# First expert step's rows gathered inside the routing stage, and stores at four stage ends issued by other queues, joined or reordered, in a one-layer hybrid decoder

**Profiler page.** One profiled execution on the slowest core, in us unless ns is written; L12 is line 12 of the kernel. 1 busy time (PEld: TensorE's weight loads), 2 busy tenths in 40 slices (PEclk: granted clock), 3 DMA queues, 4 the chain that ended last, 5 costly groups with the idle time before them and its releaser, 6 DMA issues. The chain is left out here.

```text
span 2363.0 us, 29707 instructions
## 1 busy us (share of the span) xinstructions
PE 1977.9 (84%) x9088; PEld 1074.4 (45%) x9089; DVE 882.1 (37%) x1931; ACT 596.3 (25%) x1190; POOL 454.2 (19%) x815
## 2 busy tenths in 40 slices
PE   4699969863488769679998959999999999999966
PEld 1466656521176545436765633343333343433322
DVE  6110056499778453236445631111111111111107
ACT  2100013147487722142111101111111111111115
POOL 0220000134211111002331012222222222222210
PEclk8799988975597679889997979999999999999987
DMA  9700020001000055341260367979789888998767
GB/s 367 273 0 1 0 59 3 16 28 36 1 1 1 1 215 215 144 161 58 94 236 21 120 258 236 321 214 321 243 284 354 270 266 307 318 341 296 246 196 279
DMA packets 91744, 401.88 MB, mean 170 GB/s; under 512 B 25833, under 2 KB 32745, under 8 KB 62346
## 3 DMA queue, kind: packets, MB, share of 16 engines
q1 hardware_dynamic: 64578, 296.24, 33.3%
q0 software_dynamic: 25856, 100.18, 14.7%
q10 hardware_dynamic: 1232, 4.46, 0.5%
HBM read 355.41 MB, written 63.95 MB: 177 GB/s over the span
## 5 line engine op out<-in xcount | busy, mean ns | idle before, releaser
L3125 PE MATMUL psum<-wx,hT_x 128*64 128x512 f32 x2208 | 494.8, 600 | 34.7 <-DMA wx<-in_w_e 26.4
L3125 PEld LDWEIGHTS psum<-wx,hT_x 128*64 128x64 f32 x2208 | 183.6, 138 | 345.5 <-issue 345.5
L3051 DVE COPY hT_x<-psum 128x512 f32<-128x512 f32 x69 | 47.7, 692 | 555.8 <-PE psum L3112 555.8
L3167 PE MATMUL psum<-wx,hidT_x 128*64 128x512 f32 x1104 | 252.1, 599 | 1.3 <-ACT hidT_x L3068 1.3
L3068 ACT COPY hidT_x<-psum 128x256 f32<-128x256 f32 x69 | 25.7, 372 | 491.1 <-PE psum L3151 491.1
L2421 PE MATMUL psum<-wx 128*128 128x512 f32 (+1 forms) x288 | 130.9, 615 | 1.4 <-PEq L2099 1.4
L3167 PEld LDWEIGHTS psum<-wx,hidT_x 128*64 128x64 f32 x1104 | 73.2, 136 | 127.9 <-issue 118.2
L3102 DVE TENSOR_SCALAR y_x<-psum,slot_gate 128x512 f32<-128x512 f32 x69 | 51.8, 751 | 194.8 <-PE psum L3167 189.2
L3040 POOL DMA_INDIRECT scr_acc<-y_x,add_idx x69 | 110.6, 1602 | 37.9 <-issue 37.9
L2421 PEld LDWEIGHTS psum<-wx 128*128 128x128 f32 (+1 forms) x288 | 84.6, 297 | 43.3 <-issue 16.6
L3075 ACT ACTIVATE y_x<-psum,slot_gate 128x512 f32<-128x512 f32 x69 | 47.4, 687 | 222.3 <-PE psum L3167 215.9
(11 more groups left out here) (695 smaller groups left out, 3169.7 us busy)
## 6 DMA issues: line engine op xcount, KB each, us to landing
wx<-in_w_e SPq DMA_DIRECT2D x201, 1024.0 KB, 8.9
wa<-in_w_ada SPq DMA_DIRECT2D x8, 3072.0 KB, 13.1
xt<-in_x_prompt SPq DMA_DIRECT2D x16, 512.0 KB, 5.2
f<-scr_acc SPq DMA_DIRECT2D x16, 512.0 KB, 11.9
scr_acc<-zero SPq DMA_DIRECT2D x11, 512.0 KB, 16.2
wx<-in_w_out SPq DMA_DIRECT2D x2, 2048.0 KB, 12.2
scr_x<-x POOLq DMA_DIRECT2D x8, 512.0 KB, 3.1
scr_h<-h POOLq DMA_DIRECT2D x8, 512.0 KB, 3.8
```

The lines of the kernel that those rows point to most:

```text
L3051: copy(hT[:, par, 4 * half:4 * half + 4], psum[:, half, :].rearrange("p (k c) -> p k c", k=4)).then_inc(done, 1)
L3125: mm = pe.matmul(psum[at, 2 + par, :].rearrange("p (j f) -> p j f", j=2), hT[:, par, k, at], w13[:, :, k], start=(k == 0), stop=(k == KD - 1))
L3167: mm = pe.matmul(psum[at, 5 + c, :], hidT[:, k, at], w2[:, k, c * 512:(c + 1) * 512], start=(k == 0), stop=(k == 1))
```

**Timings so far.**

| what | value |
| --- | --- |
| median of 3 runs | 2362.04 us |
| profiled execution, its own time | 2364.76 us |
| its span | 2363.0 us |
| TensorE matmul busy | 1977.9 us (84%) |
| VectorE busy | 882.1 us (37%) |
| ScalarE busy | 596.3 us (25%) |
| GpSimd busy | 454.2 us (19%) |
| stores of `mod` issued from, to | 96.4 to 101.7 us |
| last stores of the scan stage issued from, to | 453.9 to 456.0 us |
| last stores of sample attention issued from, to | 1000.4 to 1005.8 us |
| last stores of the output projection issued from, to | 1255.5 to 1256.7 us |
| first and last transpose of an expert step's rows | 1409.6 and 2263.6 us |

**Reference program.**

```python
def _decoder_layer(x, c, p, past=None):
    mod = jax.nn.silu(c) @ p['w_ada'] + p['b_ada']
    sh1, sc1, g1, sh2, sc2, g2 = jnp.split(mod[:, None, :], 6, axis=-1)
    h = x * (1 + sc1) + sh1
    u, q, k, v, qi, ki, wi = _input_projection(h, p['w_in'])
    ...
    mixed = jnp.concatenate([_rms_norm(y_ssm, p['g_ssm_out']), _rms_norm(y_att, p['g_att_out'])],
                            axis=-1) @ p['w_out']
    x = _layer_norm(ALPHA * x + g1 * mixed, p['ln1_g'], p['ln1_b'])
    h = x * (1 + sc2) + sh2
    ffn = _moe_ffn(h.reshape(b * t, D_MODEL), ...)
    x = _layer_norm(ALPHA * x + g2 * ffn, p['ln2_g'], p['ln2_b'])

def _moe_ffn(h, w_router, b_router, w_e1, w_e3, w_e2, w_s1, w_s3, w_s2):
    aff = jax.nn.sigmoid((h @ w_router).astype(jnp.float32))
    _, eidx = lax.top_k(aff + b_router.astype(jnp.float32), TOP_K_EXPERTS)
    ...
    y = lax.map(expert_block, (slot_tok.reshape(n_blocks, MOE_BLOCK), block_e))
    y = y.reshape(n_slots, d) * slot_gate[:, None].astype(h.dtype)
    routed = jax.ops.segment_sum(y, slot_tok, num_segments=n_tok + 1)[:n_tok]
    return routed + _swiglu(h, w_s1, w_s3, w_s2)
```

**Modification.** The `mod` stores of the first stage go from SyncE's queue to ScalarE's. In the scan stage the store of `ys` goes ahead of the wait for the final states, whose four stores are split over SyncE and ScalarE. In sample attention the eight stores per sample (one per head) become one with three dimensions. In the output projection the stores of `x1` and `h2` go from GpSimd to SyncE; those of the last two tiles stand behind the loads of the shared expert and the stores of zeros in its program. In routing, GpSimd clears a new buffer `rows0` and, once `slot_tok` is written, gathers the rows of expert step 0 into it. The expert stage clears two buffers in place of three, gathers only steps 1 and 2 at its start and reads the pieces of `acc` behind these gathers; TensorE does the first up projection ahead of the transposes of step 1.

```diff
@@ -191,10 +191,6 @@
             sp.dma_start(w_next[:, :, C_QI:C_V], w_all[:, :, FROM_QI:C_KI]).then_inc(w_land[1], 16)
             sp.dma_start(w_next[:, :, C_V:C_KI], w_all[:, :, FROM_V:FROM_QI]).then_inc(w_land[1], 16)
             sp.dma_start(w_next[:, :, C_KI:], w_all[:, :, C_KI:]).then_inc(w_land[1], 16)
-            sp.wait_ge(mod_sb, LBANKS)
-            for l in range(LANES):
-                sp.dma_start(scr["mod"].rearrange("r (b l c) -> l r b c", l=LANES, c=512)[l],
-                             mod[32 * l:32 * l + NR]).then_inc(mod_out, 16)
 
         @block.gpsimd
         def _(pool):
@@ -221,6 +217,10 @@
             nc.scalar.activation(z["w4"][:], z["w2"][:], ACT.Sin).then_inc(z["sin_out"], 1)
             for g in range(4, XG):
                 read_x(g)
+            act.wait_ge(mod_sb, LBANKS)
+            for l in range(LANES):
+                act.dma_start(scr["mod"].rearrange("r (b l c) -> l r b c", l=LANES, c=512)[l],
+                              mod[32 * l:32 * l + NR]).then_inc(mod_out, 16)
 
         @block.vector
         def _(dve):
@@ -889,18 +889,21 @@
         block = ctx.enter_context(nc.Block())
         y = t["u"][:].rearrange("p g s j -> p (g s j)").rearrange("p (t x) -> p t x", t=LC)
 
+        def states_out(eng, i):
+            n = ("re", "im")[i]
+            eng.dma_start(o[n + "_prompt"][0, 0].rearrange("(m g) p -> m (g p)", g=2), hp_t[:, i]
+                          ).then_inc(fin_out, 16)
+            eng.dma_start(o[n + "_sample"][0].rearrange("b (m g) p -> (b m) (g p)", g=2), hf_t[:, i]
+                          ).then_inc(fin_out, 16)
+
         @block.sync
         def _(sp):
             for i, n in enumerate(("state_ssm_re", "state_ssm_im")):
                 sp.dma_start(h0[:, i], a[n][0].rearrange("b (m g) p -> (b m) (g p)", g=2)).then_inc(h0_land, 16)
-            sp.wait_ge(fin_read, 1)
-            for i, n in enumerate(("re", "im")):
-                sp.dma_start(o[n + "_prompt"][0, 0].rearrange("(m g) p -> m (g p)", g=2), hp_t[:, i]
-                             ).then_inc(fin_out, 16)
-                sp.dma_start(o[n + "_sample"][0].rearrange("b (m g) p -> (b m) (g p)", g=2), hf_t[:, i]
-                             ).then_inc(fin_out, 16)
             sp.wait_ge(ys_read, 8)
             sp.dma_start(scr["ys"].rearrange("(b t) c -> b t c", t=NT), ys).then_inc(fin_out, 16)
+            sp.wait_ge(fin_read, 1)
+            states_out(sp, 0)
             sp.wait_ge(fin_out, 80)
 
         @block.vector
@@ -993,6 +996,8 @@
                     last = nc.scalar.copy(out, psum[:, 2 + q % 4, j * P:(j + 1) * P].rearrange(
                         "p (t i) -> p t i", t=LC))
                 last.then_inc(y_act, 1)
+            act.wait_ge(fin_read, 1)
+            states_out(act, 1)
 
         @block.tensor
         def _(pe):
@@ -1887,11 +1892,10 @@
                 sp.wait_ge(o_made, s + 1)
                 for l in range(LN):
                     b = LN * s + l
-                    for h in range(HEADS):
-                        sp.dma_start(scr["os"][b * NT:(b + 1) * NT, h * HD:(h + 1) * HD],
-                                     os_[l * HT + h * NT:l * HT + (h + 1) * NT, s % 2]).then_inc(o_out[s % 2], 16)
+                    sp.dma_start(scr["os"][b * NT:(b + 1) * NT].rearrange("t (h d) -> h t d", h=HEADS),
+                                 os_[l * HT:(l + 1) * HT, s % 2]).then_inc(o_out[s % 2], 16)
             for i in range(2):
-                sp.wait_ge(o_out[i], 16 * HEADS * NB // 2)
+                sp.wait_ge(o_out[i], 16 * NB // 2)
 
         def read_group(eng, copy, g, done):
             kind, b, j = groups[g]
...
@@ -2306,6 +2310,13 @@
 
         @block.sync
         def _(sp):
+            def store(i):
+                r = rows_of(i)
+                sp.wait_ge(x1_made, 2 * i + 2)
+                sp.dma_start(scr["x1"][i * P:i * P + r], x1[0:r, i % 2]).then_inc(x1_out[i % 2], 16)
+                sp.wait_ge(h2_made, i + 1)
+                sp.dma_start(scr["h2"][i * P:i * P + r], h2[0:r, i % 2]).then_inc(h2_out[i % 2], 16)
+
             for i in range(NTL):
                 r = rows_of(i)
                 if i >= 2:
@@ -2313,6 +2324,8 @@
                 src = a["x_prompt"][0].rearrange("(c s) d -> s c d", s=LC)[i] if i < TILES else \
                     a["x_sample"].rearrange("b t d -> (b t) d")
                 sp.dma_start(xt[0:r, i % 2], src).then_inc(x_land[i % 2], 16)
+                if i >= 2:
+                    store(i - 2)
             load_shared(sp, a, w_next, shared_land)
 
             sp.wait_ge(zero_made, 1)
@@ -2321,8 +2334,13 @@
                 sp.dma_start(scr[name][TRASH:ACC], zero[:]).then_inc(z_out, 16)
             for i in range(ACC // P):
                 sp.dma_start(scr["acc"][ACC + i * P:ACC + (i + 1) * P], zero[:]).then_inc(z_out, 16)
+            store(NTL - 2)
+            store(NTL - 1)
             sp.wait_ge(z_out, 16 * (4 + ACC // P))
             sp.wait_ge(shared_land, 64)
+            for out in (x1_out, h2_out):
+                sp.wait_ge(out[0], 16 * 5)
+                sp.wait_ge(out[1], 16 * 4)
 
         @block.gpsimd
         def _(pool):
@@ -2336,14 +2354,6 @@
                 nc.gpsimd.tensor_tensor(x1[0:r, i % 2], xr[0:r, i % 2], lg[0:r], ALU.mult).then_inc(x1_made, 1)
                 pool.wait_ge(x1_made, 2 * i + 1)
                 nc.gpsimd.tensor_tensor(x1[0:r, i % 2], x1[0:r, i % 2], lb[0:r], ALU.add).then_inc(x1_made, 1)
-                pool.wait_ge(x1_made, 2 * i + 2)
-                pool.dma_start(scr["x1"][i * P:i * P + r], x1[0:r, i % 2]).then_inc(x1_out[i % 2], 16)
-                pool.wait_ge(h2_made, i + 1)
-                pool.dma_start(scr["h2"][i * P:i * P + r], h2[0:r, i % 2]).then_inc(h2_out[i % 2], 16)
-            pool.wait_ge(x1_out[0], 16 * 5)
-            pool.wait_ge(x1_out[1], 16 * 4)
-            pool.wait_ge(h2_out[0], 16 * 5)
-            pool.wait_ge(h2_out[1], 16 * 4)
 
         @block.scalar
         def _(act):
...
@@ -2604,6 +2614,13 @@
             nc.gpsimd.iota(upto_i[:], pattern=[[LANES, STEPS]], base=LANES - 1, channel_multiplier=0)
             nc.gpsimd.iota(rank_i[:], pattern=[[1, FETCHES]], base=0, channel_multiplier=0)
             nc.gpsimd.iota(row_i[:], pattern=[[1, P]], base=0, channel_multiplier=0).then_inc(iota_made, 1)
+            nc.gpsimd.memset(r["rows0"][:], 0.0).then_inc(rows0_clear, 1)
+            pool.wait_ge(rows0_clear, 1)
+            pool.wait_ge(slots_made, 1)
+            nc.gpsimd.indirect_dma_start(
+                out=r["rows0"][:], out_offset=None, in_=scr["h2"],
+                in_offset=bass.IndirectOffsetOnAxis(ap=r["slot_tok"][:, 0:1], axis=0),
+                bounds_check=TRASH - 1, oob_is_err=False).then_inc(r["rows0_land"], 16)
 
         @block.scalar
         def _(act):
@@ -2857,7 +2874,7 @@
             seq(nc.vector.tensor_copy(filled[:], psum[:, 6, 0:STEPS]))
             seq(nc.vector.tensor_scalar(empty[:], filled[:], 0.0, empty_at[:], ALU.is_equal, ALU.mult))
             seq(nc.vector.scalar_tensor_tensor(filled[:], filled[:], -1.0, empty[:], ALU.add, ALU.add))
-            nc.vector.tensor_copy(r["slot_tok"][:, 0:STEPS], filled[:])
+            nc.vector.tensor_copy(r["slot_tok"][:, 0:STEPS], filled[:]).then_inc(slots_made, 1)
             nc.vector.tensor_scalar(r["slot_add"][:], filled[:], lane_at[:], None, ALU.add)
 
         @block.tensor
@@ -2942,13 +2959,15 @@
             return new_sem(nc, name)
 
         wx, w_land, w2_land, tab = r["wx"], r["wx_land"], r["w2_land"], r["tab"]
-        hg = sb("hg", [P, RING, D])
+        hg_rest = sb("hg", [P, RING - 1, D])
+        hg = [r["rows0"][:]] + [hg_rest[:, j] for j in range(RING - 1)]
         hT = sb("hT_x", [P, 2, KD, P])
         sa, hid, hidT = sb("sa_x", [P, 2, FE]), sb("hid_x", [P, FE]), sb("hidT_x", [P, 2, P])
         y = sb("y_x", [P, 2, D])
         gi, si = sb("gather_idx", [P, RING], I32), sb("add_idx", [P, 2], I32)
-        spare = sb("spare_x", [P, 4])
-        hg_land = [sem(f"hg_land{i}") for i in range(RING)]
+        spare, seed = sb("spare_x", [P, 2]), sb("seed_x", [P, 4])
+        spare_clear = sem("spare_clear")
+        hg_land = [r["rows0_land"]] + [sem(f"hg_land{i}") for i in range(1, RING)]
         idx_put, hg_clear = sem("idx_put"), sem("hg_clear")
         hT_ps, hT_dve, hT_act, up_ps, silu, hid_made, hidT_ps, hidT_made, dn_ps, y_dve, y_act, added = (
             sem(n) for n in ("x_hT", "x_hT_dve", "x_hT_act", "x_up", "x_silu", "x_hid", "x_hidT_ps", "x_hidT",
...
@@ -3011,15 +3030,18 @@
 
                 nc.gpsimd.tensor_tensor(spare[:, 1:2], spare[:, 0:1], spare[:, 0:1], ALU.add).then_inc(idx_put, 1)
 
-            for c in range(2):
-                pool.dma_start(spare[:, 2 * c:2 * c + 2], scr["acc"][TRASH:TRASH + P, 0:2]).then_inc(added, 16)
             for j in range(RING):
                 gather_index(j, j)
+            nc.gpsimd.memset(spare[:], 0.0).then_inc(spare_clear, 1)
```

(23 more changed lines are left out.)

**Predicted.** TensorE was taken to idle at stage ends until the slowest queue is through, and to bound the expert stage. Gains of 13 + 5 + 4 + 1 + 1 = 24 us gave 2338 us, 2331 to 2348 in 8 of 10 cases.

**Effect.** Faster: a run takes 1.2% less time than it did.

The changed kernel takes 2334.78 us (median of 4 runs, 2330.34 to 2338.52) against 2362.82 us for the kernel before (median of 4, 2360.17 to 2364.34): ratio 0.9877, 95% interval 0.9861 to 0.9893, 28.0 us less. The profiled spans are 2332.2 and 2363.0 us. The forecast was 2338 us, 2331 to 2348.

The account below looks back on a forecast made before the run.

Parts of the forecast that it names:

- That the expert start's gain reaches the end: Expert stage: TensorE is the bound, waiting only 16.6 us for weights in 490, so an earlier start is kept almost whole.
- The expert start: Start of the expert stage: the second up projection starts at 1408 to 1412 us, not about 1423; 13 us gained (11 to 15).
- The next limit: Second up projection: step 1's rows, their gather issued at about 1396 rather than 1401.8 us, landing at 1405 to 1408.
- The first up projection: Expert start: step 0's rows there by 1396.5 us, VectorE's copy done, so it runs from about 1397 to 1405 us.
- The `mod` stores: First stage's end: they hold SyncE's queue for 5.28 us; on ScalarE's they overlap the load issues, 5 us gained.
- the stores behind sample attention: End of sample attention: sixteen stores take 5.34 us to issue, two about 1.2; 4 us gained.
- The last `x1` and `h2` stores: End of the output projection: SyncE in place of GpSimd for these stores saves 0 to 2 us, put at 1.
- The scan's stores: End of the scan stage: splitting the state stores saves about 1 us.
- The way to a slower kernel: Last `x1` and `h2` stores queue behind 9.5 MB of loads and zeros, all is given back: 2368 us; slower: 0.02.

**Why the prediction was right, and where it was not.**

The forecast was 2338 us, 24 us less; 2334.8 us was measured, 28.0 us less. The main cause of the outcome is that TensorE's idle time at four stage ends and at the expert start was cut, in two nearly equal halves: with the new stage ends alone the kernel took 2349.12 us against 2364.13, with the new expert start alone 2351.71 us. By the traces the stage ends give 13.4 us and the expert start 12.3.

- **That the expert start's gain reaches the end.** The forecast argued that TensorE bounds the expert stage, since it waited only 16.6 us for weights in the last 490. Right: after the change it waited 17.9 us in the same part, and from the third up projection to the last down projection the two kernels take 844.2 and 845.0 us.
- **The expert start, forecast 13 us (11 to 15).** Right in size: against the writing of the token list the second up projection came 13.9 us earlier and the third 12.3, and the expert part alone gave 12.4 us of time. The forecast took the old start of the second up projection as about 1423 us; it was 1424.08, and from there its own new starts give 12 to 16. The next limit was named rightly, the rows of step 1: their gather was issued at 1378.87 us and TensorE turned them at 1387.84, 9.0 us later, the fast end of the 9 to 12 us allowed.
- **The first up projection, forecast about 11 us behind the token list, was at 11.0, but by luck.** The forecast had it wait for the rows of step 0, with a landing 9.2 us after issue (its 1386.1 and 9.2 make 1395.3, not the 1396.5 that it gives), and left 0.5 us for transposes and copy. The rows landed 4.1 us after issue, 5.1 us behind the list. TensorE could turn them only when its stage began, at 7.6 us, and then waited for VectorE, which cleared two buffers (1.76 and 0.48 us) ahead of its copy. From the transposes to the up projection were 3.4 us.
- **The `mod` stores, forecast 5 us, measured 4.3; the stores behind sample attention, forecast 4, measured 3.9.** Right: one queue had gone on issuing after all other engines were done. The first stage now ends with SyncE's last load issue, at 97.48 us, 1.1 us later than that issue ended before.
- **The last `x1` and `h2` stores, forecast 1 us, measured 1.9.** Most of the gain, 1.6 us, lies behind the last issue: from its end to the next stage were 5.92 us with GpSimd issuing and 4.28 with SyncE (5.94 and 4.27 in the kernels with one half of the change). The issue takes 1.1 us on either queue, and the last store landed 3.7 and 3.6 us after its issue. Why the stage ended sooner after this landing was not tried.
- **The scan's stores, forecast 1 us, measured 3.3: the term that was mis-sized.** The forecast counted only the split over two queues, and that was worth 0.9 us. It put the earlier store of `ys` at nothing, and that was worth 2.4: with `ys`, 128 KB, issued last, the next stage began 4.67 us after that issue, and 4.75 with the other stores split over two queues; with `ys` stored early it began 2.65 us after the last issue.
- **The way to a slower kernel did not come true**, that the last `x1` and `h2` stores queue behind 9.5 MB of loads and zeros. The last zeros were issued by 1217.9 us, the last tile's stores at 1240.2, and routing began 1.9 us earlier by its own stretch.

The terms sum to 25.7 us where the forecast had 24: the scan's is 2.3 too small, the others are off by less than 1 us each. The other 2.3 us of the 28.0 lie in no stretch that the change touches, and runs of the changed kernel alone differ by up to 8.2 us.

The parts of the expert start, each by what its removal from the changed kernel cost at the third up projection: the gather in routing 6.8 us, the later reads of `acc` 4.6, TensorE's order 4.2. They sum to 15.6, more than the 12.3 of all together, so the parts are not independent: what one of them wins depends on the others being there. The smaller clear was not tried alone.

**What to carry to other kernels.**

At every stage end, look for the one queue that still issues, or the one store that lands last, while the compute engines are idle: issue early what takes long to land, and join many small stores. When the next stage's first data is known before the barrier, fetch it there, and then look for the second item in line: here the first up projection came 19.1 us earlier and 12.3 were kept, since the rows of step 1, the way into the loop and a lower granted clock took the rest. Count the registers that an engine reads as it enters a loop: here five of them took 4.7 us, and a long row of matmuls ahead of the entry hid that where eight transposes did not. Reading them earlier was not tried.

**What the runs showed of the hardware.**

- **Five register reads at a loop's entry took 4.7 us of TensorE's sequencer.** That was so in the kernel before and in the changed one. Behind eight transposes of 1.16 us in total TensorE idled for 3.55 us (also with the expert part alone; 3.52 with the reads of `acc` ahead); it idled for 0.21 to 0.26 us where 32 matmuls of about 8 us stood ahead. With the rows of step 0 gathered late but TensorE's order new it idled for 0.85 us: the rows of step 1 were there early, and the sequencer read its registers while the first up projection ran.
- **A gather landed in less than half the time while the DMA engines had room.** 128 rows of 4 KB landed 4.1 us after issue in routing, with the DMA engines busy for 0.33 of that time, and 8.9 and 9.2 us after issue among the weight loads, with a share of 1.0.
- **A second queue saved issue time, not landing time.** With `ys` last, the wait behind the last issue was 4.75 us over two queues and 4.67 us on one, while the span from the last copy to the next stage fell from 7.24 to 6.37 us. The Trainium skill's page "Trainium Kernel Development and Optimization", section "Key Constraints", says that the queues all run on the same 16 DMA engines and that issuing from several only saves the sequencer's issue time; these numbers agree. Why the store of `ys`, which leaves from 8 partitions, ends the stage 2.1 us later than the others was not tried.
- **Two reads of 1 KB among weight loads took 10.9 and 6.2 us.** In the changed kernel the first read of `acc` was issued at 1381.20 us, right behind two gathers in GpSimd's queue, and landed 10.9 us later; the second, issued at 1392.37 with nothing of that queue just ahead, landed after 6.2 us. In the kernel before both reads were issued at the start of the loads and had landed by 1400.38, 6.5 us after the first. Whether the gathers ahead made the difference was not tried. Behind the gathers this wait held up nothing on TensorE's path.
